# Row sums of squares by ScalarE from x's rows, in a hybrid decoder layer on eight cores

**Trace summary.** The page is one execution under the profiler, slowest core; times in us unless marked ns, Lnnn a source line. Parts: engine busy times, 40 slices in busy tenths (PEclk is TensorE's granted clock), DMA queues, the critical chain, the costliest instruction groups (busy, mean ns, idle before and its releaser), DMA issues.

```text
span 222.4 us, 3704 instructions; the slowest of 8 cores (220.7 to 222.4 us)
## 1 busy us (share of the span) xinstructions
PE 213.4 (96%) x1357; PEld 182.0 (82%) x1357; DVE 152.0 (68%) x310; ACT 104.5 (47%) x199; POOL 116.2 (52%) x121
## 2 busy tenths in 40 slices
PE   7989999999999999999999999999999999999994
PEld 6868888778687889899997999898789889997541
DVE  2299999657689999999999999995334552302102
ACT  4494465343545498653556359572463333311100
POOL 0369949379709399999989447788410000000200
PEclk9999999999999999999999999999999999999999
DMA  5898897203673215231443424237699993020002
GB/s 136 237 327 239 247 289 170 53 7 102 145 247 74 76 44 176 89 89 58 136 138 105 142 91 129 74 106 172 186 214 361 266 349 158 10 84 0 3 0 94
DMA packets 16434, 31.28 MB, mean 141 GB/s; under 512 B 2336, under 2 KB 8608, under 8 KB 16160
## 3 DMA queue, kind: packets, MB, share of 16 engines
q1 hardware_dynamic: 16272, 31.04, 47.6%
q10 hardware_dynamic: 144, 0.00, 0.0%
HBM read 30.51 MB, written 0.52 MB: 140 GB/s over the span
## 4 chain that ended last, share of the span: by engine, by line
PE 63%; DVE 17%; POOL 6%; issue 5%; DMA 3%; ACT 2%; SPq 1%; DVEq 0%; ACTq 0%
PE ps L411 11%; PE ps L413 10%; PE ps L412 10%; DVE sq_sum L1103 8%; PE ps L746 7%; PE ps L817 6%; POOL rk L1368 4%; DMA x_raw<-in_xT 3%; PE ps L641 3%; PE ps L727 3%; PE ps L808 2%; PE ps L711 2%; DVE relus L1155 2%; POOL own_lo L1342 2%; PE ps L656 1%
## 5 line engine op out<-in xcount | busy, mean ns | idle before, releaser
L1342 POOL TENSOR_TENSOR own_lo<-raw,own_hi 128x512 fp32r<-128x512 f32 (+2 forms) x32 | 41.7, 1316 | 11.8 <-ACT own_hi L896 11.3
L1155 DVE TENSOR_SCALAR_CACHE_REDUCE relus<-scores,cand 128x1024 uint8<-128x1024 f32 x32 | 40.6, 1269 | 0.0
L411 PE MATMUL ps<-wa_hi,hT_hi 128*128 128x468 f32 x64 | 25.1, 392 | 1.3 <-DVE hT_lo L1096 0.9
L896 ACT ACTIVATE own_hi<-raw 128x512 fp32r<-128x512 f32 (+2 forms) x32 | 18.7, 592 | 15.3 <-PE ps L413 8.4
L412 PE MATMUL ps<-wa_lo,hT_hi 128*128 128x468 f32 x64 | 24.3, 380 | 0.0
L413 PE MATMUL ps<-wa_hi,hT_lo 128*128 128x468 f32 x64 | 24.1, 377 | 0.0
L1441 POOL TENSOR_SCALAR gtmp<-gss 128x4 f32<-128x4 f32 x1 | 0.2, 194 | 44.1 <-ACT osq L1070 44.1
L411 PE MATMUL ps<-wg_hi,hT_hi 128*128 128x288 f32 x64 | 20.6, 322 | 0.3
L411 PE MATMUL ps<-wv_hi,hT_hi 128*128 128x288 f32 x64 | 19.0, 296 | 0.5 <-PE ps L413 0.3
L412 PE MATMUL ps<-wv_lo,hT_hi 128*128 128x288 f32 x64 | 18.9, 295 | 0.0
L413 PE MATMUL ps<-wv_hi,hT_lo 128*128 128x288 f32 x64 | 18.9, 295 | 0.0
(11 more groups left out here) (233 smaller groups left out, 531.6 us busy)
## 6 DMA issues: line engine op xcount, KB each, us to landing
raw<-in_w_own SPq DMA_DIRECT2D x16, 256.0 KB, 2.8
wo<-in_w_out SPq DMA_DIRECT2D x8, 512.0 KB, 8.0
x_raw<-in_xT SPq DMA_DIRECT2D x14, 256.0 KB, 6.2
xu_first<-in_x SPq DMA_DIRECT2D x8, 256.0 KB, 5.6
raw<-in_w_a SPq DMA_DIRECT2D x8, 234.0 KB, 5.3
raw<-in_w_own SPq DMA_DIRECT2D x8, 224.0 KB, 2.7
w_aq<-in_w_own SPq DMA_DIRECT2D x2, 768.0 KB, 7.9
raw<-in_w_gv SPq DMA_DIRECT2D x8, 192.0 KB, 2.3
```

The costliest lines, as they stand in the source:

```text
L411: mm(out, a_hi, b_hi, start=start, stop=False, **more)
L896: run(own_hi[m % RING][:, 0:own_width(m)], raw[:, i % RAW, 0:own_width(m)], ACT.Copy).then_inc(own_rounded, 1)
L1155: link(vec.tensor_scalar(out=seen[:, 0:S], in0=scores[:, :], scalar1=threshold, scalar2=None, op0=op, op1=ALU.add, accum_out=cnt[:, :]))
L1342: gp.tensor_tensor(own_lo[m % RING][:, 0:width], raw[:, own_at(m) % RAW, 0:width], own_hi[m % RING][:, 0:width].bitcast(F32), ALU.subtract ...
```

**Starting point.**

| | us |
|---|---|
| median of 3 runs | 223.48 (223.38 to 223.54) |
| the profiled execution's own time | 224.08 |
| its span, slowest core | 222.4 (all cores: 220.7 to 222.4) |
| PE busy | 213.4 (96%) |
| DVE busy | 152.0 (68%) |
| POOL busy | 116.2 (52%) |
| ACT busy | 104.5 (47%) |
| DVE additions into sq_sum, 14 | 18.0 |
| DMA, mean over the span | 141 GB/s |

**Task.**

```python
def rms_norm(x, gain):
    y = x * lax.rsqrt(jnp.mean(x * x, axis=-1, keepdims=True) + EPS)
    return y * gain

h = rms_norm(x, norm_g)
proj = h @ w_in
(aq, ak, av, az, iq, ik, iw, pu, pz, gq, gk, gv, gg, gz) = split_columns(proj)
ya = sparse_attention(q, k, v, iq, ik, iw) * silu(az)   # top 256 keys per query, chosen by the indexer
yb = pool_mixer(pu, pool_w, pool_scale) * silu(pz)
yc = rms_norm(gla_chunked(gq, gk, gv, glog), gla_out_gain) * silu(gz)
return x + concatenate([ya, yb, yc]) @ w_out
```

**Modification.** x is loaded once more, in its natural rows (`x_nat`, two buffers of 128 x 1024). ScalarE squares each row tile with a sum over its columns (`accum_out`), which gives one column of `row_ss`; VectorE makes `rtmp` from that after the eighth. The squares of the transposed pieces, their additions, the matmuls with ones, and the waits that went with them are gone. ScalarE squares tiles 0 to 3 ahead of the rounding of w_iq and 4 to 7 behind it.

```diff
             for k in range(1, K):
                 load_w(k)
                 for half in range(2):
                     i = 2 * k + half
                     if i >= 8:
                         sp.wait_ge(hT_ready, pieces(i - 8))
-                        sp.wait_ge(x_squared, i - 7)
                     sp.dma_start(x_raw[:, i % 8, :], d["xT"][...]).then_inc(xT_in[i % 8], 16)
+            def load_rows(t):
+                if t >= 2:
+                    sp.wait_ge(x_squared, t - 1)
+                sp.dma_start(x_nat[:, t % 2, :], d["x"][tiles(t), :]).then_inc(xn_in[t % 2], 16)
+            load_rows(0)
+            load_rows(1)
             sp.dma_start(w_iq[:, :, :], d["w_iq"]).then_inc(iq_in, 16)
             for i in range(K, K + 3):
                 load_w(i)
+                load_rows(i - K + 2)
             for name, dst in (("const", ...), ..., ("valid", valid[:, :])):
                 sp.dma_start(dst, d[name]).then_inc(const_in, 16)
+            load_rows(5)
+            for t in (6, 7):
+                load_to(loaded[-1] + 1)
+                load_rows(t)
             load_to(shared_at(2, 5))
...
@@ TensorE
-                    if k == K - 2 and t == T - 1:
-                        pe.wait_ge(ms_ready, 1)
...
-                    if k == K - 2 and t == T // 2 - 1:
-                        pe.wait_ge(sq_added, 2 * K)
-                        for u in range(T):
-                            last = mm(bank[T - 1][:, SSC + u:SSC + u + 1], sq_sum[:, tiles(u)], ones[:, :], start=False, ...)
-                        last.then_inc(ss_made, 1)
...
@@ ScalarE
-            for i in range(2 * K):
+            for i in range(2, 2 * K):
                 k, cols = i // 2, slice(512 * (i % 2), 512 * (i % 2) + 512)
...
-                if i >= 4:
-                    act.wait_ge(sq_added, i - 1)
-                run(sq_sum[:, cols] if k == 0 else x_sq[:, i % 2, :], x_raw[:, i % 8, :], ACT.Square).then_inc(x_squared, 1)
+            def square_rows(t):
+                act.wait_ge(xn_in[t % 2], 16 * (t // 2 + 1))
+                run(x_nat[:, t % 2, :], x_nat[:, t % 2, :], ACT.Square, accum_out=row_ss[:, t:t + 1]).then_inc(x_squared, 1)
+            for t in range(4):
+                square_rows(t)
             act.wait_ge(iq_in, 16)
             act.wait_ge(hT_ready, len(PIECES))
-            act.wait_ge(sq_added, 2 * K)
             run(flat(wiq_hi[:, :, :]), flat(w_iq[:, :, :]), ACT.Copy).then_inc(wiq_rounded, 1)
+            for t in range(4, T):
+                square_rows(t)
...
@@ VectorE
-                dve.wait_ge(x_squared, i + 1)
-                if k == 0:
-                    dve.sem_inc(sq_added, 1)
-                else:
-                    dve.wait_ge(sq_added, i - 1)
-                    vec.tensor_tensor(sq_sum[:, cols], sq_sum[:, cols], x_sq[:, i % 2, :], ALU.add).then_inc(sq_added, 1)
...
-            dve.wait_ge(ss_made, 1)
-            vec.tensor_scalar(rtmp[:, :], bank[T - 1][:, SSC:SSC + T], 1.0 / D, EPS, ALU.mult, ALU.add).then_inc(ms_ready, 1)
+            dve.wait_ge(x_squared, T)
+            vec.tensor_scalar(rtmp[:, :], row_ss[:, :], 1.0 / D, EPS, ALU.mult, ALU.add).then_inc(ms_ready, 1)
```

More of the change, by code:

```diff
@@ L73 @@
 WARM = 5
-SSC = 480
 OUT_PARTS = [(0, 512), (512, 768), (768, D)]
@@ L118, in program @@
         neghalf = sb("neghalf", [P, T * HEADS])
-        ones = sb("ones", [P, 1])
+        row_ss = sb("row_ss", [P, T])
         rtmp = sb("rtmp", [P, T])
@@ L176, in program @@
                ("a_tok", [P, T, WA], F32, ATOK),
-               ("x_raw", [P, 8, 512], F32, XS), ("x_sq", [P, 2, 512], F32, XS + 16384), ("sq_sum", [P, S], F32, XS + 20480),
+               ("x_raw", [P, 8, 512], F32, XS), ("x_nat", [P, 2, D], F32, XS + 16384),
                ("nl", [P, T, GKW], F32, NL), ("gk", [P, T, GKW], F32, GKT)])
@@ L219, in program @@
         (w_aq, hT_own, hT_hi, hT_lo, wa_hi, wa_lo, wg_hi, wg_lo, wv_hi, wv_lo, raw, w_iq, wiq_hi, wiq_lo, ikT, iqT, relus_late,
-         a_tok, x_raw, x_sq, sq_sum, nl, gk, v_tok, kT, q_tok, qT, nlp, pscale, scores, relus, ggT,
+         a_tok, x_raw, x_nat, nl, gk, v_tok, kT, q_tok, qT, nlp, pscale, scores, relus, ggT,
          iq_tok, ksq, ksq_late, sp_r, gate, xu_first, xu_mid, xu_last, ed, qs, ks, kd7, wpd, band, eb, enb,
@@ L225, in program @@
                 "w_aq hT_own hT_hi hT_lo wa_hi wa_lo wg_hi wg_lo wv_hi wv_lo raw w_iq wiq_hi wiq_lo ikT iqT relus_late a_tok "
-                "x_raw x_sq sq_sum nl gk v_tok kT q_tok qT nlp pscale scores relus ggT iq_tok ksq ksq_late sp_r "
+                "x_raw x_nat nl gk v_tok kT q_tok qT nlp pscale scores relus ggT iq_tok ksq ksq_late sp_r "
                 "gate xu_first xu_mid xu_last ed qs ks kd7 wpd band eb enb ed7 pg_tok u_halo pooledT att "
@@ L257, in program @@
         hi_ready, hT_ready, w_ready, own_rounded = (sem(n) for n in ("hi_ready", "hT_ready", "w_ready", "own_rounded"))
-        x_squared, sq_added, ss_made, ms_ready, rstd_ready = (sem(n) for n in ("x_squared", "sq_added", "ss_made", "ms_ready", "rstd_ready"))
+        x_squared, ms_ready, rstd_ready = (sem(n) for n in ("x_squared", "ms_ready", "rstd_ready"))
+        xn_in = [sem(f"xn_in{i}") for i in range(2)]
         a_made, a_kept, b_made, b_kept, iq_made, iq_kept = (
@@ L474, in _ @@
                         last.then_inc(a_made, 1)
-                    if k == K - 2 and t == T // 2 - 1:
-                        pe.wait_ge(sq_added, 2 * K)
-                        for u in range(T):
-                            last = mm(bank[T - 1][:, SSC + u:SSC + u + 1], sq_sum[:, tiles(u)], ones[:, :], start=False, stop=(u == T - 1),
-                                      skip_group_check=True)
-                        last.then_inc(ss_made, 1)
                     if k == K - 1 and t == T // 2 - 1:
@@ L858, in _ @@
                 run(hT_hi[:, 0, first:end], flat(x_raw[:, 0:2, :])[:, first:end], ACT.Copy, scale=norm_g[:, 0:1]).then_inc(hi_ready, 1)
-            for i in range(2 * K):
+            for i in range(2, 2 * K):
                 k, cols = i // 2, slice(512 * (i % 2), 512 * (i % 2) + 512)
-                if k:
-                    act.wait_ge(xT_in[i % 8], 16 if i < 10 else 32)
-                    run(hT_hi[:, k, cols], x_raw[:, i % 8, :], ACT.Copy, scale=norm_g[:, k:k + 1]).then_inc(hi_ready, 1)
-                if i >= 4:
-                    act.wait_ge(sq_added, i - 1)
-                run(sq_sum[:, cols] if k == 0 else x_sq[:, i % 2, :], x_raw[:, i % 8, :], ACT.Square).then_inc(x_squared, 1)
+                act.wait_ge(xT_in[i % 8], 16 if i < 10 else 32)
+                run(hT_hi[:, k, cols], x_raw[:, i % 8, :], ACT.Copy, scale=norm_g[:, k:k + 1]).then_inc(hi_ready, 1)
+            def square_rows(t):
[3 more added lines that the diff above has]
+                square_rows(t)
             act.wait_ge(iq_in, 16)
             act.wait_ge(hT_ready, len(PIECES))
-            act.wait_ge(sq_added, 2 * K)
             run(flat(wiq_hi[:, :, :]), flat(w_iq[:, :, :]), ACT.Copy).then_inc(wiq_rounded, 1)
+            for t in range(4, T):
+                square_rows(t)
             r_own = rstd[:, OWN:OWN + 1]
@@ L1079, in _ @@
             vec = nc.vector
-            vec.memset(ones[:, :], 1.0)
             vec.memset(flat(nl[:, 0:2, :])[:, 0:256], 0.0).then_inc(warm_ready, 1)
@@ L1089, in _ @@
                                          in1=hT_hi[:, 0, first:end].bitcast(F32), op0=ALU.mult, op1=ALU.subtract).then_inc(hT_ready, 1)
-            for i in range(2 * K):
+            for i in range(2, 2 * K):
                 k, half = i // 2, i % 2
                 cols = slice(512 * half, 512 * half + 512)
[L1093 to L1097, removed]
-                dve.wait_ge(x_squared, i + 1)
-                if k == 0:
-                    dve.sem_inc(sq_added, 1)
-                else:
-                    dve.wait_ge(sq_added, i - 1)
-                    vec.tensor_tensor(sq_sum[:, cols], sq_sum[:, cols], x_sq[:, i % 2, :], ALU.add).then_inc(sq_added, 1)
+                dve.wait_ge(hi_ready, pieces(i))
+                vec.scalar_tensor_tensor(out=hT_lo[:, k, cols], in0=x_raw[:, i % 8, :], scalar=norm_g[:, k:k + 1],
+                                         in1=hT_hi[:, k, cols].bitcast(F32), op0=ALU.mult, op1=ALU.subtract).then_inc(hT_ready, 1)
             dve.wait_ge(wiq_rounded, 1)
             vec.tensor_tensor(flat(wiq_lo[:, :, :]), flat(w_iq[:, :, :]), flat(wiq_hi[:, :, :]).bitcast(F32), ALU.subtract).then_inc(wiq_split, 1)
-            dve.wait_ge(ss_made, 1)
-            vec.tensor_scalar(rtmp[:, :], bank[T - 1][:, SSC:SSC + T], 1.0 / D, EPS, ALU.mult, ALU.add).then_inc(ms_ready, 1)
+            dve.wait_ge(x_squared, T)
+            vec.tensor_scalar(rtmp[:, :], row_ss[:, :], 1.0 / D, EPS, ALU.mult, ALU.add).then_inc(ms_ready, 1)
             dve.wait_ge(ms_ready, 1)
```

**Estimate beforehand.** TensorE was taken to set the pace, waiting for the last square at 48.3: index queries at about 51.1 instead of 49.10, the 3 us gain spent in the wait, 2 us lost, hence 225.4 us, range 221.8 to 228.2.

**Outcome.** New time over old: 1.0516, so slower.

| | before | after |
|---|---|---|
| median | 223.51 us (223.38 to 223.66, 4 runs) | 235.23 us (234.53 to 235.24, 4 runs) |
| ratio, 95% interval | | 1.0516 (1.0496 to 1.0537) |
| span of the slowest core | 222.4 us | 233.5 us |
| spans of all cores | 220.7 to 222.4 | 230.0 to 233.5 |
| granted clock, mean over the span | 0.999 to 1.000 | 0.969 to 0.978 |

A forecast was written before the change was run, and what follows sets the result against it.

The forecast's parts named there:

- The sums and their waits come off TensorE: Before the index queries: TensorE loses 0.55 us idle, 1.95 us of row products and 0.45 us idle, about 3 us gained.
- The last square must be ready by about 43.3: Scale before the index queries: TensorE would ask at about 46.1, less 0.2 mean, 1.66 power, 0.6 first block.
- Four rounds through two buffers from 24 us on: Row tile loads: each pair 5.4 + 1.1 = 6.5 us, at best 5; ends 44 to 50, taken as 48.3.
- a shift at this point reaches the end whole: From the index queries on: TensorE is busy nearly all the time, so a shift there should reach the end whole.
- the way to the other side: Row loads: columns earlier, tiles land in 3.5 us, last square by 43.5, no waits, 220.5 us; faster given 0.27.

**Why the prediction failed, and what the change did.**

The prediction was 225.4 us with 221.8 to 228.2 as its range, slower; the change gave 235.23 us against 223.51. It had the direction and the kind of loss, a wait of TensorE for the last row tile, and missed the size by a factor of six (1.9 us forecast, 11.7 measured). Of the 9.8 us that it fell short, 5.8 lie in the start of the index queries on the slowest core (51.1 forecast, 56.94 measured) and 3.3 behind it.

**The main cause, outright.** The row scales come too late, because 4.2 MB more must pass DMA engines that were already nearly full until 35 us, and in a lesser part because they pass through two buffers only. The last row tile lands at 53.0 us on the slowest core; TensorE would have gone on at 46.2 and stands idle 10.75 us. With seven buffers, where the loads wait for next to no square, it still lands at 50.4, and TensorE stands idle 8.56 us. When only two row tiles were loaded and all eight squares taken from those, the kernel took 222.16 us, 0.9911 of before: the loads and the waits between them are the whole loss.

**The sums and their waits come off TensorE, about 3 us: right in kind, too large.** The work left TensorE, but with the loads out of the way the gain was 2.0 us. The sum came from the slowest core, where TensorE waited 0.55 us for the last addition and 0.45 us for the reading of the sums. The seven other cores of the same execution show the products at 1.84 us and neither wait. That core began its queries at 49.10, the others at 47.15 to 47.73, so its row was not the typical one.

**"The last square must be ready by about 43.3": right.** From the end of the last square to the first query 2.75 us passed (54.19 to 56.94); 46.2 less that is 43.4. The three terms named for it (0.2 for the mean, 1.66 for the power, 0.6 for the first block) come to 2.5 and would have given 43.6.

**Four rounds through two buffers from 24 us on, the last square at 48.3: the step that failed.** It ended at 54.2. The first row tile was even issued earlier than assumed, at 21.20, so the chain took 33.0 us where 24.3 were forecast. The prediction priced each load at what one 512 KB load took before, 5.4 us, and a square at 1.1, and so it treated the chain as the limit. The landing took 6.5 us in the median (4.7 to 8.3), because the added loads lengthen each other and all the rest: w_iq went from 5.4 to 10.7 us. The sixth tile stood behind six other issues (36.68 to 39.49), among them 321 and 512 KB, and landed 7.6 us after its own. The count that was left out is that of bytes. The DMA engines were busy 0.76 of the time from 36 to 37 us before the change and 0.33 from 37 to 38; 4.2 MB at about 300 GB/s is 14 us of transfers, and added from 37 us on they give an estimate of 51 us for the last landing. It was 50.4 with seven buffers and 53.0 with two.

**How bytes and chain share it was tested.** With seven buffers instead of two the last tile was issued 10.3 us earlier and landed 2.6 us earlier on core 6, and the kernel took 1.0352 of before. With six tiles loaded by half, through two buffers, it took 1.0381. With both it took 1.0172. By medians over the cores the last landing moved from 52.1 us to 49.8, to 50.3 and to 45.3: 2.3 and 1.8 us for either alone, 6.8 for both, so each limit covers a part of the other. Issuing all row tiles ahead of the next weights, with seven buffers, gave 1.0267: ScalarE then stood 6.38 us for w_iq, which it handles ahead of the last four squares.

**The clock was not priced at all.** After standing idle 8.2 to 11.4 us, TensorE on all eight cores went on at a granted clock of 0.50, its 1.2 GHz level, and on the slowest core the 24 matmuls of the index queries took 5.5 us (56.94 to 62.42) instead of 3.0 (49.10 to 52.11). The Trainium skill, "TensorE: Matmul & The Clock Gate", section "HAM oscillation — how this bites in real kernels", describes the same: a wait for DMA lets the clock fall and the next group of matmuls runs cold; the trace agrees, with 0.50 from 50 to 60 us and the queries from 56.94 on. When 9.66 us of the wait were filled with multiplications of zeros, it left the clock at 1.000 on five of eight cores, and those needed 173.5 to 174.0 us from the queries to the end against 174.9 to 176.6 after the change. The kernel as a whole was not faster for it, 1.0519 of before: in that run the last row tile came later.

The sum over the slowest core: queries 7.84 us later (56.94 - 49.10), and 3.26 us more from there to the end (176.56 against 173.3), together 11.1, the growth of its span. By medians over the cores it is 8.5 and 2.1. That a shift at this point reaches the end whole, as the prediction had it, holds; the clock comes on top. The 0.6 us by which the timed medians differ more (11.7) is not accounted for.

**Without the additions the columns arrive earlier, the way to the other side: of little help.** SyncE issued w_iq at 22.37 instead of 24.77, although two row tiles had been put ahead of it. The 2.4 us did not reach the last landing, and row tiles that land in 3.5 us, as this rival had them, were not seen: the quickest took 4.7.

The Trainium skill, "DMA: Bandwidth & Descriptors", section "Specifications", gives about 358 GB/s as the limit of HBM for one core. After the change the trace shows 264, 352 and 325 GB/s in the three stretches of 5 us from 20 to 35 us, with the DMA engines at 1.01 to 1.02 of their time: under that figure, and full. By it the added 4.2 MB would be an estimated 11.7 us; 300 GB/s makes it 14.

**What to carry to other kernels.**

Before trading compute for a reload, count its bytes against the DMA engines' busy share in the very stretch in which the data is needed, up to the deadline of the consumer; a mean over the span (141 GB/s here) says nothing of it. Price a load in a full stretch by bytes over the rate, not by the time to landing that another one had, and look for both limits, bytes and buffers, because removing one may show little. Where the result would be a single long wait of TensorE, add what the lower clock behind it costs, here about 2 us.

**What the runs showed of the hardware that was not expected.**

- A load issued 10.3 us earlier into DMA engines busy 0.97 of their time until 45 us landed only 2.6 us earlier; on the way it was 12.4 us, for 512 KB.
- ScalarE's square with a sum over 1024 columns took 1.06 us and 0.18 to 0.19 us more for reading the accumulator, which overlaps its end by 0.1 us: 1.15 us a tile, beside 0.63 us for a square of 512 columns before.
- The length of TensorE's wait alone did not tell whether the clock would fall. With seven buffers and half the bytes, core 0 stood 2.56 us and kept 1.000, while the seven others stood 2.73 to 3.70 us and ran their queries at 0.50 in part or in whole (0.985 to 0.990 as the mean over the span). Behind 9.66 us of zeros, core 4 stood 2.33 us and kept 1.000, while core 2 stood 2.14 us and went on at 1.00, then fell to 0.50 from 60 to 62 us.
